# An encoder layer in split fp32r products on one core: one plain group per feed-forward pass, another order of low parts in the merge, and head sums from two split squares

## The edit

It has four parts.

1. **Feed-forward head.** `PLAIN` goes from 2 to 1, `LOOP` from 8 to 9. PE goes from the two plain pairs of group 0 straight to the first Strassen pair. `combine` for it moves from POOL to DVE. DVE makes the four differences ahead of `plain_gates`, then the combinations, then block and difference low parts by turns, and `plain_others` last. ACT rounds block and difference by turns. The parts of w_out for group 0 are made in the first period. The loads are indexed anew.
2. **Merge.** `hidden_lo(c-1)` is made after the first branch product of piece c, and the last group's t = 0 half waits for two of the three pieces.
3. **Head sums.** ACT squares twice (an fp32 square L1354 and a rounded one L1355, both before all else in its slot), DVE subtracts (`head_square_lo`, L1786 of the new kernel, behind `head_norm` and ahead of `scores`), and PE issues two fp32r matmuls in place of the fp32 one. There is one buffer now instead of two.
4. **End.** The last tile of y is stored in three transfers, each as its piece is ready.

PE has 57 fewer instructions: 4 passes x 24 fewer, 39 more for the sums.

```diff
-PLAIN = 2
+PLAIN = 1
...
-        head_sq, _ = tensor("head_sq", [P, 2, CW], square_at)
+        head_sq, _ = tensor("head_sq", [P, CW], square_at)
+        head_parts, _ = tensor("head_parts", [P, 2, CW], square_at, F32R)
+        head_lo, head_hi = head_parts[:, 0, :], head_parts[:, 1, :]
...
-                            if t == m == 0:
-                                pe.wait_ge(hid_lo_done, h_count + 2 * NCH)
+                            if m == 0:
+                                pe.wait_ge(hid_lo_done, h_count + 2 * NCH - (1 - t))
...
                     plain_pair(group, e + 4, 1)
-                    plain_pair(group + 1, e + 8, 0)
-                    group_out(group, e + 12, hid2_hi, hid2_lo)
-                    plain_pair(group + 1, e + 28, 1)
                     for i in range(LOOP):
                         g, ev = group + PLAIN + i, e + E_HEAD + E_PERIOD * i
                         pair(g, ev, 0, number if i == 0 else None)
...
             def head_sums(slot, r):
                 n = CH[NORMED[r][1]][1]
                 sums_bank_free(slot)
-                pe.wait_ge(head_sq_done, r + 1)
-                pe.matmul(psum[:, ST, 0:n], blocks, head_sq[:, r % 2, 0:n], start=True,
-                          stop=True).then_inc(head_sum_full, 1)
+                if r == 0:
+                    pe.wait_ge(blocks_done, 1)
+                pe.wait_ge(head_lo_done, r + 1)
+                pe.matmul(psum[:, ST, 0:n], blocks_r[:], head_hi[:, 0:n], start=True, stop=False)
+                pe.matmul(psum[:, ST, 0:n], blocks_r[:], head_lo[:, 0:n], start=False, stop=True).then_inc(head_sum_full, 1)
...
-                if r >= 2:
-                    act.wait_ge(head_sum_full, r - 1)
-                act.activation(head_sq[:, r % 2, 0:width], normed_tile(r)[:, c0:c0 + width],
-                               ACT.Square).then_inc(head_sq_done, 1)
+                if r:
+                    act.wait_ge(head_sum_full, r)
+                tile = normed_tile(r)[:, c0:c0 + width]
+                act.activation(head_sq[:, 0:width], tile, ACT.Square).then_inc(head_sq_done, 1)
+                act.activation(head_hi[:, 0:width], tile, ACT.Square).then_inc(head_hi_done, 1)
...
                     plain_lo(dve, group, 1)
+                    differences(number, e)
                     plain_gates(group, e)
                     if number == 0:
                         head_gains()
-                    for j in range(2):
-                        out_lo(dve, At(group), j)
-                    differences(number, e)
-                    plain_lo(dve, group + 1, 0)
+                    combine(dve, strassen_pair(At(2 * (group + PLAIN)), number), At(group + PLAIN), 0)
+                    for n, operand in enumerate((T1, T3, T2, T4)):
+                        block_lo(dve, At(2 * (group + PLAIN)), number, 0, n)
+                        difference_lo(number, operand)
                     plain_others(e, e + 4)
-                    differences_lo(number)
-                    plain_lo(dve, group + 1, 1)
-                    plain_gates(group + 1, e + 8)
...
+            def head_square_lo(r):
+                width = CH[NORMED[r][1]][1]
+                dve.wait_ge(head_sq_done, r + 1)
+                dve.wait_ge(head_hi_done, r + 1)
+                dve.tensor_tensor(head_lo[:, 0:width], head_sq[:, 0:width], head_hi[:, 0:width].bitcast(F32),
+                                  ALU.subtract).then_inc(head_lo_done, 1)
...
                     if before and before[0] == "sums":
                         head_norm(before[1])
+                    use = ST_AT.get(slot)
+                    if use and use[0] == "sums":
+                        head_square_lo(use[1])
                     if slot in ITEM_AT:
                         scores(ITEM_AT[slot])
...
+                            if c and br == 0:
+                                hidden_lo(qt, 0, tile, c - 1)
...
-                        if c:
-                            hidden_lo(qt, 0, tile, c - 1)
...
-            for m in range(KD):
+            for m in range(KD - 1):
                 sp.wait_ge(y_done, NCH * (m + 1))
                 sp.dma_start(y_out[m, :, :], x[:, m, :]).then_inc(out_done, 16)
-            sp.wait_ge(out_done, 16 * KD)
+            for c, (c0, n) in enumerate(CH):
+                sp.wait_ge(y_done, NCH * (KD - 1) + c + 1)
+                sp.dma_start(y_out[KD - 1, :, c0:c0 + n], x[:, KD - 1, c0:c0 + n]).then_inc(out_done, 16)
```

More of the change, by code:

```diff
@@ L1184, in operand_hi, with difference_hi @@
                     act.activation(h2_hi[:, B21:B22 + 1, row, :], b_raw[:, 2:4, row, :], ACT.Copy).then_inc(h2_hi_done, 1)
[L1186 to L1189, removed]
+            def difference_hi(number, operand):
+                act.wait_ge(turned_t, 4 * number + operand)
+                act.activation(h2_hi[:, operand, :, :], t_raw[:, operand - 1, :, :], ACT.Copy).then_inc(h2_hi_done, 1)
             def first_product(e):
@@ L1266, in ffn @@
                     plain_sigmoid(group, e)
-                    for j in range(2):
-                        out_hi(act, At(group), number, j)
-                    plain_hi(act, group + 1, 0)
-                    differences_hi(number)
+                    for n, operand in enumerate((T1, T3, T2, T4)):
+                        block_hi(act, At(2 * (group + PLAIN)), number, At(group + PLAIN), 0, n)
+                        difference_hi(number, operand)
                     plain_hidden_hi(e + 4)
[L1272 to L1277, removed]
                     if t == 0:
@@ L1417, in mix @@
                 for slot in range(N_SLOTS):
+                    late, use = ST_AT.get(slot - 1), ST_AT.get(slot)
+                    if use and use[0] == "sums":
+                        head_square(use[1])
                     if slot in VALUE_AT:
@@ L1421, in mix @@
                         copies(TURN_AT[slot])
-                    late, use = ST_AT.get(slot - 1), ST_AT.get(slot)
                     if late and late[0] == "values":
                         values_by_token(late[1])
-                    if use and use[0] == "sums":
-                        head_square(use[1])
                     if slot in ITEM_AT and ITEMS[ITEM_AT[slot]]["last"]:
@@ L2093, in ffn @@
                     hidden2_lo(group, plain_quarter, hid2_hi, hid2_lo)
-                    combine(pool, strassen_pair((group + PLAIN).times(2), number), group + PLAIN, 0)
-                    hidden2_lo(group + 1, plain_quarter, hid2_hi, hid2_lo)
+                    pool.wait_ge(combined, 4 * strassen_pair((group + PLAIN).times(2), number).base + 4)
                     if t == 0:
@@ L2169, in ffn @@
                         load_out(j, At(at + 8 + j))
-                    for g, slot, done in ((1, 0, 4), (1, 1, 8), (2, 0, 12)):
-                        sp.wait_ge(psum_full, e + done)
-                        load_pair(slot, At(at + 6 * g - 2 + slot))
-                    for j in range(2):
-                        sp.wait_ge(psum_full, e + 12 + 8 * (j + 1))
-                        load_out(j, At(at + 14 + j))
-                    sp.wait_ge(psum_full, e + 32)
-                    load_pair(1, At(at + 11))
+                    for slot in range(2):
+                        sp.wait_ge(psum_full, e + 4 * (slot + 1))
+                        load_pair(slot, At(at + 4 + slot))
                     if stage is FFN1 and t == 0:
@@ L2189, in ffn @@
                     el = e + E_LAST
-                    ev, where = el - E_PERIOD, at + 16 + 6 * (LOOP - 1)
+                    ev, where = el - E_PERIOD, at + 10 + 6 * (LOOP - 1)
                     sp.wait_ge(psum_full, ev + 7)
```

24 lines of the change are left out of this document (12 added, 12 removed).

## The program it belongs to

```python
x += 0.5 * swiglu_ffn(x, g1, w_in1, w_out1)         # 2816 hidden columns
h  = rms_norm(x, g2)
qa, ka, va, qb, kb, vb, fl = split(h @ w_in)
qa, ka, qb, kb = rms_norm of each head of 64 features, times a gain
o_a = band_sink_attention(qa, ka, va, bias, sink)    # 8 heads, window of chunks
o_b = forgetting_attention(qb, kb, vb, decay)        # 8 heads, causal
x += w_out @ (sigmoid(h Wg_a) * (o_a W_a) + sigmoid(h Wg_b) * (o_b W_b))
x += 0.5 * swiglu_ffn(x, g3, w_in2, w_out2)
x += sigmoid(rms_norm(x, g4) @ w_pg) * (p @ w_pp)
```

## The kernel as it stood

| | |
|---|---|
| Median of 3 runs (lowest, highest) | 2533.7 us (2532.07, 2534.35) |
| The profiled execution: its time, its span | 2532.69 us, 2530.9 us |
| Granted TensorE clock, mean | 0.997 |
| PE busy | 2496.3 us (99%), 18,086 matmul records |
| DVE busy | 1799.7 us (71%) |
| ACT busy | 1009.1 us (40%) |
| POOL busy | 770.1 us (30%) |

### Profiler output for the unedited kernel

One profiled execution on the slowest core, in us unless ns is written; L12 is line 12 of the kernel. 1 busy time (PEld: TensorE's weight loads), 2 busy tenths in 40 slices (PEclk: granted clock), 3 DMA queues, 4 the chain that ended last, 5 costly groups with the idle time before them and its releaser, 6 DMA issues.

```text
span 2530.9 us, 46559 instructions
## 1 busy us (share of the span) xinstructions
PE 2496.3 (99%) x18086; PEld 2358.6 (93%) x18086; DVE 1799.7 (71%) x3362; ACT 1009.1 (40%) x1912; POOL 770.1 (30%) x612
## 2 busy tenths in 40 slices
PE   9999999999999999999999999999999999999999
PEld 9999999999998788777789888899999999999999
DVE  7688888788888775555443424487888878888874
ACT  5343344333336675555511111243343343433441
POOL 1455631454534000111100000225555224555320
PEclk9999999999999999999999999999999999999999
DMA  4322232222214110221121111122222222223212
GB/s 171 114 101 91 93 109 80 90 90 100 100 68 158 44 47 32 78 70 60 48 94 46 42 37 42 59 84 100 92 100 99 86 76 101 100 93 107 77 34 96
DMA packets 61851, 209.43 MB, mean 83 GB/s; under 512 B 7968, under 2 KB 10440, under 8 KB 61536
## 3 DMA queue, kind: packets, MB, share of 16 engines
q1 hardware_dynamic: 61408, 206.64, 23.2%
q10 hardware_dynamic: 256, 0.08, 0.0%
HBM read 192.11 MB, written 16.15 MB: 82 GB/s over the span
## 4 chain that ended last, share of the span: by engine, by line
PE 90%; DVE 6%; ACT 2%; issue 1%; DMA 0%; POOL 0%; SPq 0%; DVEq 0%; ACTq 0%; POOLq 0%
PE psum L706 71%; PE psum L942 7%; PE psum L1106 5%; PE psum L972 2%; PE psum L1015 2%; PE psum L991 2%; ACT probs L1382 1%; PE psum L1033 1%; DVE probs L1835 1%; DVE h_lo L1533 0%; DVE x L1678 0%; DMA other_raw<-w_units 0%; DVE probs L1864 0%; DVE w_lo L601 0%; ACT probs_t L1331 0%
## 5 line engine op out<-in xcount | busy, mean ns | idle before, releaser
L706 PE MATMUL psum<-hid_hi,w_hi 128*128 128x272 f32 (+2 forms) x1536 | 451.8, 294 | 4.9 <-DVE hid_lo L1555 4.9
L706 PE MATMUL psum<-hid_lo,w_hi 128*128 128x272 f32 (+2 forms) x1536 | 451.8, 294 | 0.0
L706 PE MATMUL psum<-hid_hi,w_lo 128*128 128x272 f32 (+2 forms) x1536 | 451.2, 294 | 0.0
L706 PE MATMUL psum<-h_hi,gate_hi 128*128 128x272 f32 x1200 | 348.7, 291 | 3.9 <-DVE b_lo L1581 2.8
L706 PE MATMUL psum<-h_hi,other_hi 128*128 128x272 f32 x1200 | 348.0, 290 | 4.0 <-DVE steps L1633 3.4
L706 PE MATMUL psum<-h_hi,gate_lo 128*128 128x272 f32 x1200 | 347.3, 289 | 0.0
L706 PE MATMUL psum<-h_hi,other_lo 128*128 128x272 f32 x1200 | 347.1, 289 | 0.0
L706 PE MATMUL psum<-h_lo,gate_hi 128*128 128x272 f32 x1200 | 345.5, 288 | 0.0
L706 PE MATMUL psum<-h_lo,other_hi 128*128 128x272 f32 x1200 | 345.4, 288 | 0.0
L1678 DVE SCALAR_TENSOR_TENSOR x<-psum,x 128x272 f32<-128x272 f32 x736 | 290.7, 432 | 52.2 <-PE psum L706 51.0
L2078 POOL TENSOR_TENSOR hid_lo<-prod,hid_hi 128x272 fp32r<-128x272 f32 x160 | 158.4, 1016 | 547.8 <-ACT hid_hi L1209 318.6
(11 more groups left out here) (233 smaller groups left out, 5508.4 us busy)
## 6 DMA issues: line engine op xcount, KB each, us to landing
w_raw<-w_units SPq DMA_DIRECT2D x149, 512.0 KB, 3.2
gate_raw<-w_units SPq DMA_DIRECT2D x88, 512.0 KB, 4.2
other_raw<-w_units SPq DMA_DIRECT2D x88, 512.0 KB, 4.3
x<-x_t SPq DMA_DIRECT2D x16, 272.0 KB, 6.9
x_saved<-x SPq DMA_DIRECT2D x8, 544.0 KB, 7.3
x<-x_saved SPq DMA_DIRECT2D x8, 544.0 KB, 8.1
y_out<-x SPq DMA_DIRECT2D x8, 544.0 KB, 3.9
f_keys<-f_cumulative SPq DMA_DIRECT2D x4, 1024.0 KB, 6.5
```

The costliest lines, as they stand in the source:

```text
L706: mm = pe.matmul(out, w, m, start=first and n == 0, stop=last and n == 2)
```

## Forecast, written ahead of the run

PE, busy 99%, was taken to bound the kernel, with hand-overs pacing the first attention. Feed-forward +5.2, mixer +6.9, merge -4.9 and end -0.7 made +6.5 us, a median of 2540 us, range 2524 to 2550.

## Measured

Change in run time: +0.26%.

The changed kernel takes 2539.23 us (median of 12 runs, 2537.69 to 2540.75), the kernel before 2532.39 (12 runs) in the same measurement: a ratio of 1.0026, 95% interval 1.0019 to 1.0034, or 6.8 us slower. The profiled execution has a span of 2537.3 us, 6.4 more than before, and a granted clock of 0.995.

A forecast was written before the change was run, and what follows sets the result against it.

The forecast's parts named there:

- Matmuls, -12.0, and the waits in the heads, +11.6: Feed-forward heads: 24 fewer matmuls in each of four passes, -12.0 us; four new PE waits on plain_others, +11.6 us.
- C: Start of DVE's combinations in a head; in pass 1 plain_others was to free the bank at C + 12.15 us.
- The clock, +5.6: Heads: half clock behind each of the four waits, 14 slow matmuls costing 1.4 us each; +5.6 us, ends 0 and 5.6.
- Passes together, +5.2: Feed-forward passes: sum of fewer matmuls, new waits and slower clock, -12.0 + 11.6 + 5.6 = +5.2 us.
- Slots 0 to 5: Mixer, first attention: chain through DVE's subtraction takes 5.29 us from sum to sum against 4.60; +6.3 us at slot 6's scores.
- Slots 6 to 23: Mixer: lag stays; +1.6 us in slot 9, subtraction 0.45 a slot in slots 10 to 23, +6.3; slot 23's sum +12.9.
- Later sums, -6.0: Mixer's later 18 sums, where PE paces: 0.28 us saved each, 5.0, and about 1.0 of waits on squares; -6.0 us.
- Merge, -4.9, and end, -0.7: Merge: waits on hidden tiles go, -4.9 us despite a later POOL sum; end: smaller last transfer, -0.7 us.
- The rival with the clock holding: Heads: clock does not fall behind the waits, 2534.4 us, or 2535.8 with one fall behind the longest; chance 0.20.
- my sign of being wrong: Heads: the forecast would be wrong if the clock stays at 1.00 behind the wait on plain_others.
- The one with the mixer at PE's pace: Mixer: subtraction ready in time, all 39 sums gain 0.28 us and the waits on squares go; 2516.5 us, chance 0.17.
- The collision of DVE and POOL: Heads: DVE's low parts slow while POOL works, 1.8 us more in each head, 7 us; 2547 us, chance 0.12.

The follow-up runs named there:

- ffn_only: The kernel before with only part 1 of the change, the feed-forward head; 2535.94 us, ratio 1.0009.
- experiment 2: Price of the halved clock: traces and mean clocks of ffn_only, lo_behind_scores and lo_ahead_of_norm, plus others_one_up against the changed kernel, measured at 2534.33 us.
- others_one_up: The changed kernel with plain_others made ahead of the last difference's low part; 2534.33 us, ratio 1.0005 to the kernel before.
- sums_only: The kernel before with only part 3 of the change, the split head sums; 2539.79 us, ratio 1.0024.
- lo_first_slots: The changed kernel with the subtraction of slots 1 to 5 made at the end of the slot before, ahead of the take-over; 2539.7 us.
- late_sums: The changed kernel with fp32 sums, two buffers and old ACT order for the 21 sums up to slot 23, split sums only later; 2528.69 us.
- lo_ahead_of_norm: The changed kernel with the subtraction of slots 0 to 5 made ahead of head_norm in its slot; 2537.84 us.
- lo_behind_scores: The changed kernel with the subtraction of slots 9 to 23 made behind the scores of its slot; 2537.67 us.

## Looking back

### Why the prediction was right

The time was forecast at 2540 and came out at 2539.2. The mechanism holds in every stage: the waits on `plain_others`, the half clock behind most of them, the lag that grows to slot 23 and shrinks behind it. That the sum came within 1 us is in part luck, since errors of 1 to 3 us in single terms have both signs.

- **Matmuls, -12.0, and the waits in the heads, +11.6.** Against these forecasts, the heads' waits were 10.2 in all. Those of passes 0 and 2 were right to 0.1 (4.01, 2.59); those of passes 1 and 3 were 0.5 and 0.8 too high, since the weights' landing, from which C was taken, is earlier against PE's pair than before. With 5.1 for the slow matmuls that makes 3.3, and the heads are 4.5 longer. For the 1.2 that remain the sum has no term. In pass 1, at full clock, the head is 0.9 shorter and not 3.0 - 1.7 = 1.3; in pass 2 of `ffn_only`, also at full clock, it is 0.05 shorter and not 3.0 - 2.6 = 0.4. So by my estimate from these two a wait costs 0.4 more than PE's idle time.
- **The clock, +5.6.** 5.1 in the heads of the profiled execution, as 2.2, 0, 1.5 and 1.4 instead of four times 1.4. As a rule the term was mis-read: experiment 2 shows no fixed price, and other profiles with the same waits pay less. The fall behind the new wait on `sum_m`, 1.4, was left out of the sum.
- **Passes together, +5.2.** +5.95 by the stages, but that takes in the 1.4 behind `sum_m`; the heads, which the sum was about, gave +4.5.
- **Slots 0 to 5.** Forecast +6.6 at the sum of slot 5, with steps of 5.29; it was +6.98, with 5.39.
- **Slots 6 to 23.** The way from the sum of slot 5 to that of slot 23 grew by 5.5, where the forecast had 6.3. Its price of the subtraction, 0.45 a slot, was mis-sized: slots 11 to 23 took 2.1 more than before, or 2.8 in `others_one_up`, where the clock does not fall in slot 10, and moving the subtraction brought them back to what they took before. That is 0.2 a slot. The steps from slot 9 to 11 took 3.3 more, of which 0.7 go with the clock at half behind the wait of 2.16 (2.6 in `others_one_up`); the forecast had 1.6 and two slots of 0.45 there, 2.5. That 0.7 makes no difference at slot 23: both kernels take 133.1 us from the sum of slot 5. The error of the subtraction did not show in the sum, since the forecast also let the lag shrink by 1.3 from the scores to the sum of slot 23. +12.9 against +12.5 is luck in that part.
- **Later sums, -6.0.** -5.8.
- **Merge, -4.9, and end, -0.7.** -4.86 up to `sum_m` and -0.6 in the trace. With the 1.4 behind `sum_m` that is -4.1 for both, beside -4.4 measured by themselves.

The rival with the clock holding was right for single passes of single profiles, so my sign of being wrong, a clock at 1.00 behind a wait, did come in pass 1. The one with the mixer at PE's pace falls with `sums_only`. The collision of DVE and POOL did not come in the changed kernel, whose low parts took 1.2 each; it came as soon as `plain_others` was moved up.

### To carry to other kernels

Matmuls taken from an engine that is 99% busy pay only if the order of the engine that feeds it has the room; work out the time at which each product's last input and bank are ready, in the written order, before counting the gain. An operation that is made cheaper on the bounding engine by a step on another belongs where that engine idles (the 18 later sums, -5.8) and not where its hand-overs pace (the first 21). When a wait is removed by moving work up, look at what that work triggers on a third engine.

### What was not expected of the hardware

The granted clock is not a function of the wait before it. Behind waits of 2.57 to 2.59 us in pass 2, in the same place, it fell to 1.2 GHz in the changed kernel, `lo_first_slots` and `late_sums`, and stayed at 2.4 GHz in `ffn_only`, `lo_ahead_of_norm` and `lo_behind_scores`. In the heads of passes 1 and 3 it stayed behind 1.80 and 1.85 and fell behind 1.84 and 1.87. Behind waits of 2.7 to 2.8 on `sum_m` it fell in seven profiles and stayed in four. Behind 2.80 and more in pass 0 it fell each time.

It also fell where no long wait stands. At 1268 us, behind four waits of at most 0.7 us, the clock of the changed kernel is at half, and so is that of the kernel before in the same place:

```profile
1259.10:1262.40 3.30, 3.12 (x5) 1.85 (x6) 0.00 (x0) 3.29 (x7) 0.00 (x0) 0.50 0.17 38
```

`sums_only` passed there at full clock and gained 1.6 us on both. So this fall is no part of the +6.8, but a single profile can differ by that much from its twin. The runs of one kernel lie 2 to 10 us apart; that the number of such falls makes this spread is likely from the mean clocks of experiment 2, and not shown.
